# Compressed steps spread further apart in the step order of a sparse attention stage

## The chip, the cores and the metric

The kernel runs on one Trainium2 chip, on 8 NeuronCores that share nothing: each core takes two of the sixteen sequences and writes its own part of the output. A core has TensorE (PE, matrix products), VectorE (DVE), ScalarE (ACT, here mostly exponentials), GpSimd (POOL) and SyncE (SP), which run their own instruction streams and meet at semaphores. The metric is the device time of the slowest core in microseconds.

## The reference

One decoder layer: a sparse attention branch and a differential attention branch read the same projection of x, are merged by gates and projected, then a layer norm, a SwiGLU network and a second layer norm follow. The change lies in the sparse branch alone:

```python
q_rot = rope_partial(q_nsa, pos)
k_cmp = compress_blocks(k_c, ...)            # 127 compressed keys per group
v_cmp = compress_blocks(v_c, ...)
o_cmp, probs = compressed_attention(q_nsa, k_cmp, v_cmp)
idx = select_blocks(probs, S)                # top 8 of 32 blocks of 64 keys, per query and group
o_slc = selected_attention(q_rot, rope_partial(k_s, pos), v_s, idx)
o_win = window_attention(q_rot, rope_partial(k_w, pos), v_w)     # last 512 keys
gates = jax.nn.sigmoid(g_nsa)
y_a = gates[..., 0] * o_cmp + gates[..., 1] * o_slc + gates[..., 2] * o_win
```

There are 2 groups with 4 heads each, 2048 positions, and 64 channels per head. The choice of blocks is shared by the four heads of a group: it is made from the sum of their compressed probabilities.

## The kernel before

A core works through its two sequences one after the other, in stages that end with all engines waiting for each other (`end_stage`): projections (np), sparse attention (na), projections of the other branch (dp), differential attention (da), merge (mg), output projection (wo), network (ff). The stage na is the functions `pe_na`, `act_na`, `pool_na`, `dve_na`; all four walk the same list of steps, made by `nsa_steps`.

The list is made of eight units (g, Q): a group g and a block Q of 512 queries. A step is one exponential of at most 128x1024 scores, keys on the partitions. A unit with Q = 0 has 3 window and selected steps per head (12), Q = 1 has 6 (24), Q = 2 has 8 (32), Q = 3 has 10 (40). A compressed step ("cmp") is one per head and unit: 128 compressed keys by 512 queries. Since the selection of a unit needs the compressed probabilities of its four heads, the compressed steps of a unit stand among the steps of the unit before it.

Step n on the engines:
- TensorE, `scores` (L842): into two PSUM banks, one of two pairs (n mod 2), once exponential n - 2 is done. The first step of a unit with Q > 0 waits for the masks of that unit (`maskv`).
- ScalarE (L907): exponential into one of six tiles PT.
- GpSimd (L924, L928, L932): masks the edges of the tile, with affine_select (128x512 for a compressed step, 128x128 pieces for the others).
- TensorE, three steps later, `turns` and then `values` (compressed L857, others L860): in the loop, `scores(n)` comes first, then `turns` and `values` of step n - 3. The compressed product goes to bank 6, which is single: the first of a head waits until VectorE has read the last head's (`cev`). Window sums (bank 5) and selected sums (bank 4) wait likewise (`wev`, `sev`).
- VectorE, when a head's sum of a kind is complete: `close_cmp` (L959, L948, L950, L965, L967, L970: scale by the gate, and sum the probabilities in `pri`), `close_win` (L948, L950, L1003, L1005), `close_sel` (L948, L950, L1013, L1015). After the fourth compressed one comes `choose` (L975 to L988, which ends with `nsel`).

Marks on two kinds of step make TensorE transpose something in bank 7, and VectorE copy it out. `selT` transposes `nsel` (L874), and `masks` copies it four times into the query tiles (L996, sets `maskv`). `yT` transposes the finished output of two heads (L886), and `keep_y` copies it (L1021). Each transposition waits until the one before it is copied out. On VectorE, masks and keep_y of a step stand ahead of its closings.

Before the change the first unit's four compressed steps open the list, and those of the next unit stand behind the first four steps of a unit, at the places 1, 3, 5 and 7 counted from the unit's start. `selT` stands at place 12.

Of the kernel before, what the change touches and what calls it, by code (L numbers as in the profile page):

```python
# [232 lines left out]
def nsa_steps(s):  # L233


    units = [(s, g, Q) for g in range(2) for Q in range(NQ)]
    out = []

    def head_banks(u, hh):
        Q = u[2]  # L240
        d = [(4 * Q + o, 128 * o, 512, "causal") for o in range(4)]
        p = [(4 * Q - 4 + o, 0, 128 * (o + 1), "old") for o in range(4)]
        if Q == 0:
            return [[("win", d[0])], [("win", d[1]), ("win", d[3])], [("win", d[2]), ("sel", d[2])],
                    [("sel", d[1]), ("sel", d[3])], [("sel", d[0])]]
        banks = [[("win", d[0])], [("win", d[1]), ("win", d[3])], [("win", d[2]), ("win", p[1])],
                 [("win", p[2]), ("win", p[0])], [("win", p[3])]]
        banks += [[("sel", (kb, 0, 512, None))] for kb in range(4 * Q)]
        return banks + [[("sel", d[0])], [("sel", d[1]), ("sel", d[3])], [("sel", d[2])]]

    def add(segs, **more):
        out.append({"segs": segs, "width": max(x[7] + x[6] - x[5] for x in segs),
                    "masked": any(x[8] for x in segs), "unit_starts": False, "selT": None, "yT": [], **more})

    def cmp_step(u, hh):
        add([("cmp", u[1], u[2], hh, 0, 0, 512, 0, "cmp", True, True)])

    for hh in range(4):
        cmp_step(units[0], hh)
    for i, u in enumerate(units):  # L260
        base = []
        for hh in range(4):
            banks = head_banks(u, hh)
            left = {kind: sum(x[0] == kind for bank in banks for x in bank) for kind in ("win", "sel")}
            full = dict(left)
            for j in range(0, len(banks), 2):
                segs = []
                for jj, bank in enumerate(banks[j:j + 2]):
                    off = 512 * jj
                    for kind, (kb, c0, c1, mask) in bank:  # L270
                        segs.append((kind, u[1], u[2], hh, kb, c0, c1, off, mask, left[kind] == full[kind],
                                     left[kind] == 1))
                        left[kind] -= 1
                        off += c1 - c0
                base.append((hh, j + 2 >= len(banks), segs))
        for j, (hh, last, segs) in enumerate(base):
            add(segs, unit=u, unit_starts=j == 0 and u[2] > 0)
            if j < 4 and i + 1 < len(units):
                cmp_step(units[i + 1], j)
        n0 = len(out) - len(base) - (4 if i + 1 < len(units) else 0)  # L280
        if i + 1 < len(units) and units[i + 1][2]:
            out[n0 + 12]["selT"] = units[i + 1]
        ends = [n for n in range(n0, len(out)) for x in out[n]["segs"] if x[0] == "sel" and x[10]]
        out[ends[1] + 3]["yT"].append((u, 0))
        if i:
            out[n0 + 2]["yT"].append((units[i - 1], 1))
    for n, st in enumerate(out):
        st["key"] = (s, n)
    return out
# [60 lines left out]
def emit(nc, es, known):  # L350
# [473 lines left out]

    def pe_na(s):
        steps = nsa_steps(s)

        def scores(n):
# [71 lines left out]
    def act_na(s):  # L900
        steps = nsa_steps(s)
        for n, st in enumerate(steps):
            b = 2 * (n % 2)
            act.wait_ge(*at("nqk", (s, n)))
            if n >= NPT:
                act.wait_ge(*at("npv", (s, n - NPT)))
            act.activation(out=PT[n % NPT][:, 0:st["width"]],  # L907
                           in_=ps[:, b:b + 2, :].rearrange("p a b -> p (a b)")[:, 0:st["width"]], func=AF.Exp,
                           scale=0.125).then_inc(*tick("nexp", (s, n)))
        end_stage(act, "act", s, "na")  # L910

    def pool_na(s):
        steps = nsa_steps(s)
        for u in range(4):
            dp_weights(s, u)
        pool.dma_start(out=wdv[:], in_=D["wdv"], max_dma_last_dim=2048).then_inc(*land("wdv", s))
        for n, st in enumerate(steps):
            if not st["masked"]:
                continue
            pool.wait_ge(*at("nexp", (s, n)))  # L920
            for kind, g, Q, hh, kb, c0, c1, off, mask, opens, closes in st["segs"]:
                if mask == "cmp":
                    p_ = PT[n % NPT][:, off:off + 512]
                    af = pool.affine_select(out=p_, in_=p_, pattern=[[1, 512]], compare_op=ALU.is_ge, fill=0.0,  # L924
                                            base=Q * 512 - 31, channel_multiplier=-16)
                elif mask == "causal":
                    p_ = PT[n % NPT][:, off:off + 128]
                    af = pool.affine_select(out=p_, in_=p_, pattern=[[1, 128]], compare_op=ALU.is_ge, fill=0.0, base=0,  # L928
                                            channel_multiplier=-1)
                elif mask == "old":  # L930
                    p_ = PT[n % NPT][:, off + c1 - c0 - 128:off + c1 - c0]
                    af = pool.affine_select(out=p_, in_=p_, pattern=[[-1, 128]], compare_op=ALU.is_gt, fill=0.0, base=0,  # L932
                                            channel_multiplier=1)
            af.then_inc(*tick("nmask", (s, n)))
        end_stage(pool, "pool", s, "na")
# [880 lines left out]
```

## Time and profile before

| | |
|---|---|
| median of 3 runs | 2863.98 us (2861.66 to 3041.16) |
| the profiled execution | 2860.05 us |
| its span on the slowest core (core 5) | 2858.4 us; the others 2836.3 to 2858.3 |
| TensorE busy | 2520.2 us (88%) |
| VectorE busy | 1264.0 us (44%) |
| ScalarE busy | 1168.0 us (41%) |
| GpSimd busy | 789.4 us (28%) |
| exponentials of the sparse stage (L907) | 496, 438.2 us busy, 934 ns each; 114.7 us idle before them |
| chain that ended last | TensorE 68%, VectorE 12%, ScalarE 10%, issue 6% |
| granted TensorE clock, mean of core 5 | 0.949 |

Times are of one execution, recorded on each core; "busy" counts overlapping instructions once. The granted clock is a share of 2.4 GHz: 1.0 is full speed and 0.5 is 1.2 GHz. A releaser ("<-") is the instruction whose end let a waiting one start. Since stages have different limits, the shares above say little on the sparse stage. It is read from its own windows and timelines.

### The profile page before, as it was taken

The numbers are of one execution on the slowest core, as the hardware profiler recorded it, in microseconds if no ns is written. First come the engines' busy times: TensorE is split into PE (matmuls) and PEld (weight loads), VectorE is DVE, ScalarE is ACT, GpSimd is POOL, SyncE is SP. The second block draws the span as 40 slices with busy tenths as digits, with TensorE's granted clock in tenths as the row PEclk, the third lists the DMA queues.
The fourth block names the chain that finished last, engine by engine and source line by source line (L and its number), as shares of the span: only waits on it lengthen the run. The fifth ranks groups of instructions, "written<-read, shape, count | busy, mean of one in ns | idle before, by whom it ended". The sixth has DMA issues, their size and how long they took to land.

```text
span 2858.4 us, 48812 instructions; the slowest of 8 cores (2836.3 to 2858.4 us)
## 1 busy us (share of the span) xinstructions
PE 2520.2 (88%) x16544; PEld 1270.5 (44%) x16544; DVE 1264.0 (44%) x2696; ACT 1168.0 (41%) x1482; POOL 789.4 (28%) x1429
## 2 busy tenths in 40 slices
PE   4977789888899899999978777898888998999998
PEld 2445454444444444444435454444444443444443
DVE  4754544234456512222685636433444564122227
ACT  2358791366613511011534697615664144110112
POOL 1144431123203610010641444202331055001018
PEclk9969899989999999999999798999999999999999
DMA  9520003510133162051674000035002134223212
GB/s 183 67 31 2 2 2 40 71 20 9 12 74 82 50 79 37 1 78 23 154 146 60 13 2 2 5 41 82 9 9 72 11 89 70 37 30 48 38 15 118
DMA packets 177759, 136.94 MB, mean 48 GB/s; under 512 B 89328, under 2 KB 162288, under 8 KB 177008
## 3 DMA queue, kind: packets, MB, share of 16 engines
q0 software_dynamic: 159024, 70.24, 21.0%
q1 hardware_dynamic: 18496, 63.59, 7.0%
q8 instruction: 142, 2.33, 0.3%
q14 instruction: 97, 0.79, 0.1%
HBM read 183.57 MB, written 16.78 MB: 70 GB/s over the span
## 4 chain that ended last, share of the span: by engine, by line
PE 68%; DVE 12%; ACT 10%; issue 6%; DMA 2%; POOL 1%; DVEq 1%; ACTq 0%; POOLq 0%; SPq 0%
PE ps L547 12%; PE ps L1596 11%; PE ps L1565 10%; PE ps L1570 10%; ACT PT L907 7%; PE ps L1175 4%; PE ps L1161 4%; PE ps L842 3%; PE ps L1479 2%; PE ps L1145 2%; PE ps L1078 2%; PE ps L1357 2%; PE ps L1365 2%; DVE ac L1282 1%; DMA xf<-x 1%
## 5 line engine op out<-in xcount | busy, mean ns | idle before, releaser
L907 ACT ACTIVATE PT<-ps 128x1024 bf16<-128x1024 f32 (+1 forms) x496 | 438.2, 934 | 114.7 <-PE ps L842 111.2
L1610 ACT ACTIVATE sgt<-ps 128x512 bf16<-128x512 f32 x176 | 105.3, 598 | 631.2 <-PE ps L1565 631.2
L1218 ACT ACTIVATE DT<-ps 128x1024 bf16<-128x1024 f32 (+1 forms) x288 | 277.2, 979 | 178.2 <-PE ps L1145 177.7
L1565 PE MATMUL ps<-h1T,wgub 128*128 128x512 bf16 x1408 | 338.6, 384 | 10.4 <-DMA wgub<-wgu 9.7
L1634 DVE TENSOR_TENSOR AT<-ps,sgt 128x512 bf16<-128x512 f32 x176 | 121.8, 692 | 509.7 <-PE ps L1570 478.8
L1570 PE MATMUL ps<-h1T,wgub 128*128 128x512 bf16 x1408 | 334.6, 381 | 0.0
L1596 PE MATMUL ps<-WDN,AT 128*128 128x512 bf16 x1408 | 306.8, 379 | 0.0
L928 POOL TENSOR_SCALAR_AFFINE_SELECT PT<-PT 128x128 bf16<-128x128 bf16 x512 | 144.3, 304 | 294.4 <-ACT PT L907 291.0
L1161 PE MATMUL ps<-VD,DT 128*128 128x129 bf16 x2176 | 192.9, 231 | 28.3 <-DVE ac L1282 18.5
L1565 PEld LDWEIGHTS ps<-h1T,wgub 128*128 128x128 bf16 x1408 | 138.3, 99 | 177.6 <-issue 18.0
L1570 PEld LDWEIGHTS ps<-h1T,wgub 128*128 128x128 bf16 x1408 | 138.5, 98 | 168.4 <-issue 3.9
L1596 PEld LDWEIGHTS ps<-WDN,AT 128*128 128x128 bf16 x1408 | 137.1, 98 | 162.9
L842 PE MATMUL ps<-Tq,KE 96*128 96x512 bf16 (+3 forms) x640 | 182.3, 368 | 29.6 <-ACT PT L907 19.3
L860 PEld LDWEIGHTS ps<-VSW,PT 128*128 128x128 bf16 x3296 | 162.5, 102 | 86.2 <-issue 36.1
L860 PE MATMUL ps<-VSW,PT 128*128 128x65 bf16 x3296 | 183.6, 200 | 12.6 <-DVE ytmp L1003 8.1
L1547 POOL DMA_DIRECT2D wgub<-wgu x44 | 38.6, 878 | 555.9 <-PE ps L1570 441.9
L1161 PEld LDWEIGHTS ps<-VD,DT 128*128 128x128 bf16 x2176 | 140.7, 102 | 102.0 <-issue 83.5
L1175 PE MATMUL ps<-xT,mwbuf 128*128 128x512 bf16 x512 | 155.3, 408 | 15.8 <-DVE YB L1318 15.7
L547 PE MATMUL ps<-xT,wbuf 128*128 128x512 bf16 x640 | 144.4, 387 | 21.3 <-SPq L540 11.0
L547 PE MATMUL ps<-xT,dwbuf 128*128 128x512 bf16 x640 | 142.8, 387 | 2.2 <-DVEq L540 2.2
L842 PE MATMUL ps<-Tq,KW 96*128 96x512 bf16 x448 | 103.0, 334 | 32.3 <-ACT PT L907 30.0
L1479 PE MATMUL ps<-WO,MT 128*128 128x512 bf16 x512 | 118.8, 388 | 0.0
(197 smaller groups left out, 3337.1 us busy)
## 6 DMA issues: line engine op xcount, KB each, us to landing
wgub<-wgu POOLq DMA_DIRECT2D x44, 512.0 KB, 5.5
xf<-x SPq DMA_DIRECT2D x32, 512.0 KB, 5.4
z2acc<-x SPq DMA_DIRECT2D x32, 512.0 KB, 7.5
out<-z2acc SPq DMA_DIRECT2D x32, 512.0 KB, 2.8
WDN<-wdn POOLq DMA_DIRECT2D x44, 256.0 KB, 10.3
mwbuf<-wgm POOLq DMA_DIRECT2D x32, 256.0 KB, 4.5
wbuf<-wn POOLq DMA_DIRECT2D x20, 256.0 KB, 8.6
dwbuf<-wd POOLq DMA_DIRECT2D x20, 256.0 KB, 4.6
```

Of the source, the lines that this page charges most:

```text
L547: mm = pe.matmul(pb(bank)[0:width, :], lhsT=w[:, k, :], rhs=xT[:, k, tg * 512:(tg + 1) * 512], start=k == 0, stop=k == 7)
L842: mm = pe.matmul(pb(b + off // 512)[:, off % 512:off % 512 + c1 - c0], lhsT=left, rhs=right, start=True, stop=True)
L860: mm = pe.matmul(pb(acc)[:, 65 * qb:65 * qb + 65], lhsT=p_, rhs=VSW[:, kb, v0 + g, 0:65], start=opens and c == c0, stop=closes and c + 128 ...
L907: act.activation(out=PT[n % NPT][:, 0:st["width"]], in_=ps[:, b:b + 2, :].rearrange("p a b -> p (a b)")[:, 0:st["width"]], func=AF.Exp, sc ...
L928: af = pool.affine_select(out=p_, in_=p_, pattern=[[1, 128]], compare_op=ALU.is_ge, fill=0.0, base=0, channel_multiplier=-1)
L1161: mm = pe.matmul(pb(4 + i // 3)[:, i % 3 * 129:i % 3 * 129 + 129], lhsT=DT[n % NDT][:, p0:p0 + 128], rhs=VD[:, kb, st["H"], 0:129], start= ...
L1175: mm = pe.matmul(pb(7), lhsT=mwbuf[t % 4][:, k, :], rhs=xT[:, k, tg * 512:(tg + 1) * 512], start=k == 0, stop=k == 7)
L1218: act.activation(out=DT[n % NDT][:].rearrange("p (c q) -> p c q", c=2)[:, :, 0:w], in_=ps[:, b:b + 2, 0:w], func=AF.Exp, scale=0.125).then ...
L1479: mm = pe.matmul(pb(b + hf), lhsT=MT[:, kc, tt * 128:(tt + 1) * 128], rhs=WO[:, kc, hf * 512:(hf + 1) * 512], start=kc == 0, stop=kc == 7)
L1565: mm = pe.matmul(pb(b), lhsT=wgub[j % 3][:, k, 0:128], rhs=h1T[:, k, cs], start=k == 0, stop=k == 7)
L1570: mm = pe.matmul(pb(b + 1), lhsT=wgub[j % 3][:, k, 128:256], rhs=h1T[:, k, cs], start=k == 0, stop=k == 7)
L1596: mm = pe.matmul(pb(b + hf), lhsT=AT[:, jj, tt * 128:(tt + 1) * 128], rhs=WDN[:, jj, hf * 512:(hf + 1) * 512], start=jj == 0, stop=jj == 10)
```

## The change

Only `nsa_steps` changes, so only the order of steps, with the marks that hang on it.

```diff
-    for hh in range(4):
-        cmp_step(units[0], hh)
     for i, u in enumerate(units):
-        base = []
+        base, n0 = [], len(out)
...
+        after = [3, 4, 5, 6] if i == 0 else [0, 2, 4, 6] if len(base) == 12 else [0, 3, 6, 9]
         for j, (hh, last, segs) in enumerate(base):
+            if i == 0 and j < 4:
+                cmp_step(u, j)
             add(segs, unit=u, unit_starts=j == 0 and u[2] > 0)
-            if j < 4 and i + 1 < len(units):
-                cmp_step(units[i + 1], j)
-        n0 = len(out) - len(base) - (4 if i + 1 < len(units) else 0)
+            if j in after and i + 1 < len(units):
+                cmp_step(units[i + 1], after.index(j))
         if i + 1 < len(units) and units[i + 1][2]:
-            out[n0 + 12]["selT"] = units[i + 1]
+            out[n0 + (16 if i == 0 or len(base) > 12 else 12)]["selT"] = units[i + 1]
```

In a long unit (Q > 0) the next unit's compressed steps stand at places 1, 5, 9 and 13, and `selT` at 16 in place of 12. In unit (1,0) they stand at 1, 4, 7 and 10, and `selT` stays at 12. In the first unit its own compressed steps stand at 0, 2, 4 and 6, each before one of the first four other steps, and the next unit's at 8, 10, 12 and 14; `selT` stays at the seventeenth step of the list. The mark `yT` of the first two heads stands three steps behind the end of the second head's selected sum, as before: in the Q = 0 units that was the step of `selT`, and is now one or two steps ahead of it; in the Q = 1 units it is place 18, as before.

TensorE at the start of the stage (L842 with QU: compressed scores; with Tq: window, KW, and selected, KE; L857: compressed values; the last number of a name is its buffer). Before:

```order
L842 MATMUL ps<-QU_72,kcmpL_82 128x512
L842 MATMUL ps<-QU_72,kcmpH_84 128x512
L842 MATMUL ps<-QU_73,kcmpL_82 128x512
L842 MATMUL ps<-QU_73,kcmpH_84 128x512
L857 MATMUL ps<-VC_86,PT_125 128x97 x4
L842 MATMUL ps<-Tq_64,KW_78 128x512
L842 MATMUL ps<-Tq_64,KW_78 128x384
L842 MATMUL ps<-Tq_64,KW_78 128x128
L857 MATMUL ps<-VC_86,PT_126 128x97 x4
```

And of the change:

```order
L842 MATMUL ps<-QU_72,kcmpL_82 128x512
L842 MATMUL ps<-Tq_64,KW_78 128x512
L842 MATMUL ps<-Tq_64,KW_78 128x384
L842 MATMUL ps<-Tq_64,KW_78 128x128
L842 MATMUL ps<-QU_72,kcmpH_84 128x512
L842 MATMUL ps<-Tq_64,KW_78 128x256
L842 MATMUL ps<-Tq_64,KE_76 128x256
L842 MATMUL ps<-Tq_64,KE_76 128x384
L842 MATMUL ps<-Tq_64,KE_76 128x128
L857 MATMUL ps<-VC_86,PT_125 128x97 x4
L842 MATMUL ps<-QU_73,kcmpL_82 128x512
L860 MATMUL ps<-VSW,PT_126 128x65 x8
```

The first compressed values still come after four steps of scores, but the second compressed values no longer follow them directly.

VectorE in unit (0,1), from the end of the selection (nsel) on. Before, with the closing of the first head's selected sum, the masks, and the closings of the second head up to the output's copy:

```order
L988 TENSOR_SCALAR nsel<-pn 128x128
L948 RECIPROCAL r_139<-ps 128x4
L950 TENSOR_TENSOR rg_141<-r_139,GT 128x4
L1013 TENSOR_TENSOR ytmp<-ps,rg_141 128x256
L1015 TENSOR_TENSOR ybf_134<-ysum_132,ytmp 128x4x64
L996 COPY Tq_64<-ps 32x512
L996 COPY Tq_65<-ps 32x512
L996 COPY Tq_66<-ps 32x512
L996 COPY Tq_67<-ps 32x512
L948 RECIPROCAL r_138<-ps 128x4
L950 TENSOR_TENSOR rg_140<-r_138,GT 128x4
L1003 TENSOR_TENSOR ytmp<-ps,rg_140 128x256
```

And of the change, where the selected sum that is closed in between is the second head's:

```order
L988 TENSOR_SCALAR nsel<-pn 128x128
L948 RECIPROCAL r_139<-ps 128x4
L950 TENSOR_TENSOR rg_141<-r_139,GT 128x4
L1013 TENSOR_TENSOR ytmp<-ps,rg_141 128x256
L1015 TENSOR_TENSOR ybf_134<-ysum_132,ytmp 128x4x64
L996 COPY Tq_64<-ps 32x512
L996 COPY Tq_65<-ps 32x512
L996 COPY Tq_66<-ps 32x512
L996 COPY Tq_67<-ps 32x512
L1021 COPY YA<-ps 128x512
```

The output's copy, which stood eight instructions further down, now follows the masks directly.

## Rows read from the trace of the kernel before

**Rows 1.** ScalarE's timeline: start, length, instruction, count, idle time before and its releaser.

```profile
265.75 1.51 ACT L907 ACTIVATE PT<-ps 128x1024 bf16<-128x1024 f32 x2 [0.40 <-PE ps L842]
...
274.40 9.38 ACT L907 ACTIVATE PT<-ps 128x1024 bf16<-128x1024 f32 x10 [0.19 <-PE ps L842]
```

**Rows 2.** Windows: length, busy of PE, PEld, DVE, ACT, POOL, clock, DMA, GB/s.

```profile
156.60:190.30 33.70, 21.10 (x148) 11.71 (x149) 19.30 (x75) 15.02 (x21) 16.49 (x44) 0.51 0.58 63
190.30:222.70 32.40, 27.07 (x285) 17.06 (x283) 20.54 (x74) 24.88 (x28) 15.52 (x50) 0.78 0.01 2
222.70:260.00 37.30, 29.61 (x365) 18.84 (x362) 19.68 (x71) 32.33 (x36) 15.99 (x53) 0.95 0.01 2
260.00:303.10 43.10, 34.48 (x441) 22.03 (x437) 14.96 (x50) 39.78 (x44) 15.18 (x53) 1.00 0.01 2
303.10:328.70 25.60, 14.77 (x148) 9.28 (x145) 17.11 (x64) 12.49 (x16) 12.36 (x39) 0.71 0.00 1
...
396.20:434.40 38.20, 32.21 (x426) 21.08 (x422) 10.64 (x34) 37.52 (x40) 12.53 (x48) 1.00 0.01 2
```

**Rows 3.** TensorE's timeline in unit (0,2), columns as in rows 1.

```profile
231.56 0.59 PE L842 MATMUL ps<-Tq,KE 96*128 96x512 bf16 x2
234.32 0.33 PE L857 MATMUL ps<-VC,PT 128*128 128x97 bf16 x4 [2.17 <-DVE ysum L967]
```

**Rows 4.** The same timeline in unit (0,3).

```profile
270.65 0.33 PE L857 MATMUL ps<-VC,PT 128*128 128x97 bf16 x4 [1.22 <-DVE ysum L967]
```

**Rows 5.** TensorE's waits, whole span: total us, times, longest.

```profile
PE ps L857 <- DVE ysum L967: 42.8, 39, 2.3
...
PE ps L886 <- DVE Tq L996: 9.6, 4, 2.4
```

**Rows 6.** VectorE's timeline, unit (0,2): fourth compressed closing to the end of choose.

```profile
234.76 0.16 DVE L959 TENSOR_SCALAR d<-ps 128x4 f32<-128x4 f32 x1 [0.39 <-PE ps L857]
...
235.31 0.17 DVE L950 TENSOR_TENSOR rg<-r,GT 128x4 f32<-128x4 f32 x1
...
236.61 0.29 DVE L975 TENSOR_TENSOR pri<-pri,selvalid 128x128 f32<-128x128 f32 x1
...
238.38 0.23 DVE L988 TENSOR_SCALAR nsel<-pn 128x128 bf16<-128x128 f32 x1
```

**Rows 7.** TensorE's timeline in a regular stretch of unit (0,3).

```profile
285.57 0.35 PE L860 MATMUL ps<-VSW,PT 128*128 128x65 bf16 x6
286.05 0.59 PE L842 MATMUL ps<-Tq,KE 96*128 96x512 bf16 x2
286.48 0.41 PE L860 MATMUL ps<-VSW,PT 128*128 128x65 bf16 x8
...
288.40 0.39 PE L886 MATMUL ps<-ident,ybf 128*128 128x128 bf16 x4
```

**Rows 8.** VectorE's timeline, unit (0,2): a selected closing, then the masks.

```profile
238.83 0.18 DVE L948 RECIPROCAL r<-ps 128x4 f32<-128x4 f32 x1 [0.22 <-PE ps L860]
...
240.38 1.41 DVE L996 COPY Tq<-ps 32x512 bf16<-32x512 bf16 x4
```

**Rows 9.** VectorE's waits from 160 to 187 us: total, times, longest.

```profile
DVE d L959 <- PE ps L857: 9.9, 6, 6.4
```

**Rows 10.** TensorE's timeline at the end of unit (0,0).

```profile
185.47 0.61 PE L874 MATMUL ps<-ident,nsel 128*32 128x128 bf16 x4
188.48 0.59 PE L886 MATMUL ps<-ident,ybf 128*128 128x128 bf16 x4 [2.41 <-DVE Tq L996]
...
189.10 1.04 PE L842 MATMUL ps<-Tq,KW 96*128 96x512 bf16 x3
```

**Rows 11.** VectorE's timeline in unit (1,0).

```profile
307.42 0.57 DVE L950 TENSOR_TENSOR rg<-r,GT 128x4 f32<-128x4 f32 x1
...
316.50 0.16 DVE L959 TENSOR_SCALAR d<-ps 128x4 f32<-128x4 f32 x1 [0.54 <-PE ps L857]
```

## Prediction

> **What bounds the kernel now.** I read the windows of the attention stage first, then ScalarE's timeline, TensorE's timeline, VectorE's timeline, and the waits. The stage runs from about 155 to 435 us in the first sequence and again from 1560 to 1838 us. In its regular stretches ScalarE's exponentials set the pace: ten steps take 9.38 + 0.19 = 9.57 us, 0.957 us each [rows 1]. A compressed step has half the width, but a pair of one compressed and one wide step takes 1.51 + 0.40 = 1.91 us [rows 1], as long as two wide ones: the next wide scores wait for the wide exponential two steps earlier. So a compressed step costs a whole slot wherever it stands, and moving it gains nothing by itself. What can be won is the time by which a unit (one group and one Q block) exceeds its steps times 0.957.
>
> In the first sequence the units (g, Q) take, from the windows [rows 2]: (0,0) 33.7 us for 20 steps, 14.6 over; (0,1) 32.4 for 28, 5.6 over, at a mean granted clock of 0.78, since it begins at the low clock of the first unit; (0,2) 37.3 for 36, 2.8 over; (0,3) 43.1 for 44, 1.0 over; (1,0) 25.6 for 16, 10.3 over. The last unit, which holds no compressed steps, takes 38.2 for 40, none over. So the excess stands beside compressed steps. (1,1) and (1,2) repeat (0,1) and (0,2).
>
> Two things make it. In the long units TensorE waits once for about 2.17 us in the middle of a step, for VectorE to have emptied bank 6 after the previous head's compressed step [rows 3]; in (0,3) it is 1.22 us [rows 4]. In all it waited 42.8 us for that line, 39 times [rows 5]. In the two Q = 0 units VectorE itself is nearly without a break: every head closes a window, a selected and a compressed sum there.
>
> **The change, part by part.** No instruction is added or removed. On TensorE, ScalarE and GpSimd compressed steps trade places with others; on VectorE the closings follow. No DMA moves: those of the stage are issued before its first step. There are four effects.
>
> *1. The stall on bank 6 goes.* In (0,2) the third compressed closing stands behind the first window closing on VectorE, and the fourth head's values wait for it. With three other steps between compressed ones instead of one, two slots (1.9 us) more lie between such closings, and the wait was 2.17 us in a place where a window closing also stood between. I take it as gone in (0,1), (0,2), (0,3), (1,1), (1,2). In (0,3), which has no selection behind it, that is the whole excess: 0.9 us gained.
>
> *2. A new wait, for the selection.* The fourth compressed step moves from place 7 to place 13 of a long unit, but the transposes of the selection only from 12 to 16: five slots between become three. From the end of the fourth head's values (234.32 + 0.33) to the selection's last instruction (238.38 + 0.23) VectorE needs 3.96 us, with no other closing in between [rows 3, 6]. TensorE comes to the transposes in the third slot after those values: in a regular stretch from 285.57 + 0.35 to 288.40, 2.5 us [rows 7]. So it will wait 1.5 us. Behind it stand the values of that step and the scores of the next; ScalarE has one exponential's cover and then idles. Price of such a stall: 1.22 us of waiting went with 1.0 us of excess, 2.17 with 2.8 (it brought down the clock too: 0.95 over (0,2), 1.00 over (0,3)) [rows 2 to 4]. For 1.5 I take 1.5. So (0,2) and (1,2) go from 2.8 to 1.5, a gain of 1.3 each (bounds: 1.8 if the wait costs 1.0, 0 if it costs 2.8).
>
> In the Q = 1 units a second wait follows. The transposes of the finished output stand only two steps behind the selection's, share its bank, and wait until the masks are copied. VectorE first closes the second head's selected sum and then copies four masks: 238.83 to 240.38 + 1.41, 2.96 us [rows 8]. TensorE gets there after a transpose, two values and two scores, about 2.0 us (0.43 to 0.48 us each) [rows 7]. So 0.9 us more waiting, against the 2.17 us wait and some short ones that go. Bounds of the gain: 1.3 as in (0,2), a loss of 1; I take 0.4 each.
>
> *3. Unit (0,0).* VectorE's order of work up to the masks holds the same closings, but the eight compressed ones no longer stand in a row. Before, each of them waits for TensorE and TensorE for it. Of VectorE's 9.9 us of waiting here 6.4 lie before the first closing, which hangs on GpSimd's start and stays; 3.5 remain, in five waits of 0.7 [rows 9]. One of them (between the first two) stays: 2.8 gained. The output's transposes now come two steps ahead of the selection's: 0.4 us of copying moves in front of the masks, but the transposes and values that TensorE did behind the masks, 188.48 to 189.10, no longer stand before the next unit's scores [rows 10]: 0.6 gained. Sum 3.0 (bounds 0.5, if half the idle time reappears elsewhere, and 5).
>
> *4. Unit (1,0).* The same with less to win: the one long gap on VectorE is 0.54 us before the last compressed closing [rows 11], with some of 0.17 to 0.3 about 0.8; minus 0.4, plus 0.6: 1.0 gained (bounds 0 and 2).
>
> The Trainium skill, page "SBUF — State Buffer", section "SBUF: two separate sides", says that VectorE instructions with two SBUF inputs and GpSimd instructions lock one port pair for a whole instruction. The trace agrees: the same 128x4 product takes 0.17 us or 0.57 [rows 6, 11]. It speaks against this change, since the chain of the selection is made of such instructions and now has three slots instead of five to hide in; the sum by it is that of the slower rival below.
>
> **The sum.** Per sequence 3.0 + 0.4 + 1.3 + 0.9 + 1.0 + 0.4 + 1.3 = 8.3 us; two sequences 16.6. The profiled execution took 2860.05 us (its span 2858.4): 2843.5. The median shown is 3.9 us above it, so 2847.5, and I say 2848.
>
> **Rivals.**
>
> *The waits just move (no visible change).* The selection's wait costs as much as the old one, 2.8, in all four units, and the Q = 1 units lose 1 each. Then per sequence 3.0 + 0.9 + 1.0 - 2 = 2.9, in all 6 us: 2858. For it: the clock fell after every wait of 2.17 us. Against: the new wait is shorter.
>
> *Slower: the selection's chain meets GpSimd.* Six of its instructions and the closing's have two SBUF inputs. If each meets one 0.4 us delay as in 0.57 against 0.17 [rows 6, 11], 2.4 us are added and the wait is 3.9. At the old wait's price per us (1.3) that costs 5.1 instead of 2.8, a loss of 2.3 in four units, and with the second wait 1 more in two: 11.2 lost, 4.9 gained, 6.3 a sequence: 2864 + 13 = 2877. It decides once the wait in these four units is over about 2.7 us (1.3 x 2.7 is 3.5, and four times 0.7 with the 2 us of the second waits uses up the 4.9 gained). This is what the rule of the Trainium skill's page "SBUF — State Buffer" would make of the new place. Against: the chain of 3.96 us was measured while GpSimd was masking window steps too.
>
> *Everything goes.* All 42.8 us of waiting for bank 6 [rows 5] and the masks' 9.6 [rows 5] vanish and nothing comes in their place: 2864 - 52 = 2812. Against: VectorE's work bounds the Q = 0 units, and the distance of 2.5 us is short of 3.96.
>
> **How the numbers follow.** The forecast (2838 to 2857) has 0.60, the moved waits (up to 2866) 0.22, the slower one 0.12, everything gone 0.06. Leaving out half of the last and the upper part of the third gives the range 2834 to 2867. About 2% (57 us) is what a measurement of this kernel can tell from no change. No case reaches it; for what I overlook I leave 0.02 on each side, 0.96 within.
>
> **What would show it.** In the profile after: the row "PE ps L857 <- DVE ysum L967" falls from 42.8 us to under 20. A new row of TensorE waiting at the selection's transposes (L874) for nsel stands at about 8 x 1.5 = 12 us, and waits at L886 for the masks near places 16 to 18 of the Q = 1 units. (0,3) takes 42.2 us, (0,2) 36.0, (0,0) 30.7, (1,0) 24.6, and (0,1) and (1,1) stay. Step 2 is wrong if L874 waits under 0.5 or over 2.5 us each; step 3 if (0,0) still takes over 33 us. The forecast as a whole is wrong if the time is above 2866 or under 2834.

## The result, and the profile after

The changed kernel takes 2847.43 us (median of 6 runs) against 2861.74 us (6 runs) of the kernel before on the same chip: ratio 0.9946, 95% interval 0.9931 to 0.9962. A second comparison on another occasion gave 0.9943 (0.9925 to 0.9962). The prediction was 2848 us, within 2% of before, and both held. Runs in which one die was disturbed by a lower clock are left out of every ratio here, and since too few then remain of e2, e5, e7, e8 and e9, these five have no ratio and are judged by the lengths of their units.

Here are the windows of the changed kernel, unit by unit (slowest core, now core 3, first sequence; columns as in rows 2).

```profile
158.70:189.60 30.90, 19.34 (x145) 11.12 (x146) 19.67 (x76) 14.69 (x20) 16.07 (x43) 0.56 0.61 69
189.60:221.50 31.90, 25.78 (x285) 16.78 (x283) 19.53 (x73) 24.79 (x29) 15.15 (x50) 0.81 0.01 2
221.50:257.50 36.00, 28.09 (x364) 18.29 (x361) 19.62 (x71) 32.06 (x36) 15.52 (x53) 1.00 0.01 2
257.50:299.30 41.80, 34.34 (x441) 22.29 (x437) 14.25 (x50) 39.69 (x45) 15.26 (x53) 1.00 0.01 2
299.30:323.70 24.40, 14.33 (x148) 8.87 (x146) 17.25 (x65) 12.56 (x17) 11.97 (x39) 0.74 0.00 1
...
391.90:430.10 38.20, 32.22 (x425) 21.09 (x421) 10.64 (x34) 37.49 (x40) 12.52 (x48) 1.00 0.01 2
```

Against [rows 2], (0,0) went from 33.7 to 30.9 us, (0,2) from 37.3 to 36.0, (0,3) from 43.1 to 41.8, (1,0) from 25.6 to 24.4; (0,1) is 31.9 for 32.4, and the last unit is unchanged at 38.2.

One core's windows depend on where its clock fell. So the table gives means over the eight cores, each unit counted from its first exponential to that of the next. The rows come from each core's timeline of L907.

| us, sequence 1 / sequence 2 | (0,0) | (0,1) | (0,2) | (0,3) | (1,0) | (1,1) | (1,2) | (1,3) | both stages |
|---|---|---|---|---|---|---|---|---|---|
| before | 33.7 / 33.7 | 31.3 / 30.7 | 37.3 / 37.3 | 43.2 / 42.8 | 25.6 / 25.7 | 30.6 / 31.1 | 37.4 / 37.2 | 38.1 / 38.3 | 554.0 |
| after | 30.8 / 31.0 | 31.0 / 30.8 | 36.6 / 36.3 | 41.8 / 42.1 | 24.4 / 24.6 | 30.9 / 31.3 | 36.2 / 37.4 | 38.1 / 38.3 | 541.6 |

The stages give 12.4 of the 14.3 us; the rest is within what the intervals leave open (0.0015 of 2862 is 4 us). The page's row of the exponentials tells the same: 108.3 us idle before them, 114.7 before.

```profile
L907 ACT ACTIVATE PT<-ps 128x1024 bf16<-128x1024 f32 (+2 forms) x496 | 436.7, 932 | 108.3 <-PE ps L842 104.1
```

TensorE's waits of the changed kernel, whole span (total, times, longest), to be set beside [rows 5]:

```profile
PE ps L874 <- DVE r L948: 23.7, 12, 2.8
...
PE ps L857 <- DVE ysum L967: 10.2, 12, 1.9
PE ps L842 <- DVE Tq L996: 8.1, 4, 2.1
...
PE ps L886 <- DVE Tq L996: 1.8, 3, 1.0
```

The wait for bank 6 (L857) fell from 42.8 us to 10.2. Most of what fell came back under other names. L874, the transposes of the selection, is new with 23.7 us. (The releaser is called r L948, since on VectorE that instruction starts before the last one of the selection has ended; it is `nsel` that is waited for.) The wait for the masks, 9.6 us at L886 before, now stands at L842, the next unit's first scores, with 8.1.

Here is TensorE's timeline in unit (0,2) of the changed kernel: the fourth head's compressed values, and the transposes three slots later.

```profile
236.16 0.34 PE L857 MATMUL ps<-VC,PT 128*128 128x97 bf16 x4
236.64 0.59 PE L842 MATMUL ps<-Tq,KE 96*128 96x512 bf16 x2
...
238.55 0.49 PE L842 MATMUL ps<-Tq,KE 96*128 96x384 bf16 x3
240.59 0.38 PE L874 MATMUL ps<-ident,nsel 128*32 128x128 bf16 x4 [1.55 <-DVE r L948]
```

The values no longer wait ([rows 3] have 2.17 us in front of them), and the transposes wait 1.55 us. VectorE's chain between them is the one of [rows 6]:

```profile
236.60 0.16 DVE L959 TENSOR_SCALAR d<-ps 128x4 f32<-128x4 f32 x1
...
240.11 0.23 DVE L988 TENSOR_SCALAR nsel<-pn 128x128 bf16<-128x128 f32 x1
```

From 236.50 to 240.34 it takes 3.84 us, for 3.96 forecast. And in (0,1) the second wait stands where it was expected, at the output's transposes behind the masks:

```profile
210.00 0.38 PE L874 MATMUL ps<-ident,nsel 128*32 128x128 bf16 x4 [1.51 <-DVE r L948]
...
212.75 0.58 PE L886 MATMUL ps<-ident,ybf 128*128 128x128 bf16 x4 [1.02 <-DVE Tq L996]
213.13 0.64 PE L860 MATMUL ps<-VSW,PT 128*128 128x65 bf16 x8
```

The last row's 0.64 us, for 0.41 at full clock, shows a price that can come on top: on this core the granted clock fell to half at 211.8 us, behind the first wait and as the second began, and stayed there until 218.6.

```profile
211.85:218.50 6.65, 5.75 (x51) 3.91 (x52) 3.02 (x11) 4.26 (x5) 2.87 (x11) 0.50 0.02 4
```

It need not come. Cores 0 and 1 had the same two waits in this unit (1.5 and 1.02 us), and their clock stayed at full behind them.

VectorE's waits in (0,0), from 158 to 188 us, are three instead of the six of [rows 9]; the first one, 6.4 us, stays:

```profile
DVE d L959 <- PE ps L857: 7.9, 3, 6.4
```

### The profile page after: what moved, and what is told of

The parts are those of the page before. It is cut to its first block, busy times and chain, and to the rows that moved or that the text cites. A ratio compares the mean times of both kernels' runs of the same rounds, so it can differ in the third digit from the quotient of the medians.

```text
span 2845.6 us, 48812 instructions; the slowest of 8 cores (2837.0 to 2845.6 us)
## 1 busy us (share of the span) xinstructions
PE 2509.9 (88%) x16544; PEld 1270.3 (45%) x16544; DVE 1260.7 (44%) x2696; ACT 1164.1 (41%) x1482; POOL 785.8 (28%) x1429
## 4 chain that ended last, share of the span: by engine, by line
PE 67%; DVE 11%; ACT 11%; issue 6%; DMA 3%; POOL 1%; DVEq 1%; ACTq 0%; POOLq 0%; SPq 0%
PE ps L547 12%; PE ps L1596 11%; PE ps L1565 10%; PE ps L1570 10%; ACT PT L907 8%; PE ps L1161 4%; PE ps L1175 3%; PE ps L842 3%; PE ps L1479 2%; PE ps L1145 2%; PE ps L1078 2%; PE ps L1365 2%; PE ps L1357 2%; DVE ac L1282 1%; DMA xf<-x 1%
## 5 line engine op out<-in xcount | busy, mean ns | idle before, releaser
L907 ACT ACTIVATE PT<-ps 128x1024 bf16<-128x1024 f32 (+2 forms) x496 | 436.7, 932 | 108.3 <-PE ps L842 104.1
L1161 PE MATMUL ps<-VD,DT 128*128 128x129 bf16 x2176 | 189.6, 228 | 29.5 <-DVE ac L1282 19.4
L842 PE MATMUL ps<-Tq,KE 96*128 96x512 bf16 (+3 forms) x640 | 182.5, 368 | 34.7 <-ACT PT L907 25.2
L1175 PE MATMUL ps<-xT,mwbuf 128*128 128x512 bf16 x512 | 149.2, 395 | 16.3 <-DVE YB L1318 16.2
L842 PE MATMUL ps<-Tq,KW 96*128 96x512 bf16 x448 | 105.2, 340 | 40.4 <-ACT PT L907 30.6
```

Of the source, the lines that this page charges most:

```text
L842: mm = pe.matmul(pb(b + off // 512)[:, off % 512:off % 512 + c1 - c0], lhsT=left, rhs=right, start=True, stop=True)
L907: act.activation(out=PT[n % NPT][:, 0:st["width"]], in_=ps[:, b:b + 2, :].rearrange("p a b -> p (a b)")[:, 0:st["width"]], func=AF.Exp, sc ...
L1161: mm = pe.matmul(pb(4 + i // 3)[:, i % 3 * 129:i % 3 * 129 + 129], lhsT=DT[n % NDT][:, p0:p0 + 128], rhs=VD[:, kb, st["H"], 0:129], start= ...
L1175: mm = pe.matmul(pb(7), lhsT=mwbuf[t % 4][:, k, :], rhs=xT[:, k, tg * 512:(tg + 1) * 512], start=k == 0, stop=k == 7)
```

## The experiments

### One part at a time

e1_first_only keeps the new order in (0,0) alone:

```diff
-        after = [3, 4, 5, 6] if i == 0 else [0, 2, 4, 6] if len(base) == 12 else [0, 3, 6, 9]
+        after = [3, 4, 5, 6] if i == 0 else [0, 1, 2, 3]
...
-            out[n0 + (16 if i == 0 or len(base) > 12 else 12)]["selT"] = units[i + 1]
+            out[n0 + (16 if i == 0 else 12)]["selT"] = units[i + 1]
```

> Only the first unit (0,0) has the new order; everything behind it is as before. Theory (VectorE's idle time between the compressed closings is what the new order uses): (0,0) falls from 33.6 us to about 30.9 in both sequences, (0,1) to (1,3) stay within 0.5 us, the time falls by 5.5 us, ratio about 0.998. Rival (the gain of (0,0) is only shifted, since VectorE's backlog is carried into (0,1)): (0,1) gets longer by as much, ratio 1.000. The earlier row shows the wait for nsel in (0,0) of 2.5 us in the changed kernel; it stays here.

Measured: ratio 0.9984 (0.9969 to 0.9999). (0,0) takes 30.9 and 31.1 us, the units behind it 31.0 / 30.8, 37.7 / 37.3 and 43.2 / 42.8, and both stages 548.8 for 554.0. The gain of 2.7 us a sequence stays; nothing is given back in (0,1).

e2_long_only keeps it in the units with Q > 0 alone:

```diff
+        if i == 0:
+            for hh in range(4):
+                cmp_step(u, hh)
-        after = [3, 4, 5, 6] if i == 0 else [0, 2, 4, 6] if len(base) == 12 else [0, 3, 6, 9]
+        after = [0, 3, 6, 9] if len(base) > 12 else [0, 1, 2, 3]
...
-            if i == 0 and j < 4:
-                cmp_step(u, j)
```

> Only the long units (Q > 0) have the new order and the later selT; (0,0) and (1,0) are as before. Theory (the 2.17 us stall on bank 6 goes, a 1.5 us wait for nsel comes): waits for bank 6 in the long units vanish, four waits at L874 of about 1.55 us per sequence less the two of the Q = 0 units, (0,3) 43.0 to 41.9, (0,2) and (1,2) 37.3 to 36.5, (0,1) and (1,1) change by less than 1 us. The time falls by 4 to 7 us, ratio 0.998. Rival (the long units give nothing, all of the gain stands in the Q = 0 units): ratio 1.000, (0,2) and (1,2) at 37 or more.

Measured: the stages take 549.9 us: (0,3) 41.8 and 42.1, (0,2) 36.6 and 35.8, (1,2) 36.6 and 37.7, (0,1) 31.2 and 31.3, (1,1) 30.9 and 31.3, and (0,0) stays at 33.7 and 33.5. The Q = 2 units are 36.7 in the mean for 36.5 forecast; the rival's 37 is reached by one of the four. Its lines stand one further down. The eight waits for the selection are there and those for bank 6 are more than halved (the rest stand in the Q = 0 units):

```profile
PE ps L858 <- DVE ysum L968: 18.9, 18, 2.1
PE ps L875 <- DVE r L949: 13.2, 8, 1.9
```

The parts add up: 5.2 us from the first, 4.1 from the second, and 2.3 from (1,0) make 11.6, against 12.4 for all. The last of them is read from the changed kernel itself (25.65 to 24.5 twice); no run has (1,0) alone.

### The distance of the selection

e3_select_later and e4_select_sooner change the place of `selT` alone, in the changed kernel:

```diff
-            out[n0 + (16 if i == 0 or len(base) > 12 else 12)]["selT"] = units[i + 1]
+            out[n0 + {12: 16 if i == 0 else 12, 24: 20, 32: 18}[len(base)]]["selT"] = units[i + 1]
```

```diff
+            out[n0 + {12: 16 if i == 0 else 12, 24: 14, 32: 14}[len(base)]]["selT"] = units[i + 1]
```

> The changed kernel with selT two slots later in Q = 2 units (place 18) and four later in Q = 1 units (place 20, behind the output's transposes at 18). Theory (the wait at L874 is only distance: 2.5 us of slots against 3.96 us of VectorE's chain): the waits of 1.5 us at L874 and of 1.0 us at L886 in long units vanish, (0,2) and (1,2) fall to 34.8 us, (0,1) and (1,1) to about 28.5, the clock stays full in them. Gain over the changed kernel 2 x (1.8 + 1.6 + 2 x 2) about 13 us: 2834 us, ratio 0.990. Rival (VectorE is late as such, and the wait comes back at the start of the next unit or at the next closing): ratio 0.994 as for the changed kernel, with new waits at L842 for Tq or at L860 for ytmp in the long units.

> The changed kernel with selT two slots sooner in all units with Q > 0 (place 14, directly behind the fourth compressed step). Theory: the wait at L874 grows by two slots to about 3.4 us in the eight long-unit cases; the 1.0 us wait at L886 in Q = 1 units goes. At 1.0 to 1.3 us of time per us of wait the Q = 2 units take 2.0 to 2.5 us more (38.5 to 39), the Q = 1 units about 1 to 1.5 more; in all 12 to 16 us over the changed kernel: about 2862, ratio 1.000. It prices the wait and tells whether the rival in which the new wait exceeds the old one would have been slower. Rival (ScalarE has cover for a longer wait, the price per us is well under 1): ratio 0.996 or less.

Measured: later gives 0.9887 (0.9844 to 0.9929), its profiled execution took 2826.18 us, and the stages 525.7 us. Sooner gives 0.9999 (0.9981 to 1.0017), and 557.7. TensorE's waits, first of the later one, then of the sooner one:

```profile
PE ps L874 <- DVE r L948: 10.5, 4, 2.8
```

```profile
PE ps L874 <- DVE nsel L988: 29.0, 8, 4.0
PE ps L874 <- DVE r L948: 10.5, 4, 2.8
```

Each has the four waits of the Q = 0 units, 10.5 us. The eight others, 13.2 us in the changed kernel (23.7 - 10.5), are zero in the one and 29.0 in the other. Place 18 (20 in the Q = 1 units) does without a wait for the selection, as in (0,1) of the later one; but just ahead of it stands another:

```profile
210.46 0.38 PE L886 MATMUL ps<-ident,ybf 128*128 128x128 bf16 x4 [0.88 <-DVE ybf L1015]
...
212.13 0.40 PE L874 MATMUL ps<-ident,nsel 128*32 128x128 bf16 x4
```

This is the output's transpose, for which VectorE has to close the second head's selected sum first, and it comes to that only behind the selection. It stands in all eight long units with a selection: 0.9, 1.3, 1.6 and 1.5 us where Q = 1, 0.3 to 0.6 where Q = 2. In the sum over the kernel:

```profile
PE ps L886 <- DVE ybf L1015: 10.6, 10, 1.9
```

In the changed kernel this row has 3.7 us in 2 waits, those at the ends of the stages. So 13.2 us of waiting went and 6.9 came, and the rival is right in part: something does come back, though less, and far from all. The theory had the Q = 2 units at 34.8 us and they take 34.6 to 34.9; it had the Q = 1 units at about 28.5 and they take 28.8 to 29.1, still 2 us over 28 x 0.957 = 26.8. In all 13 us were forecast and the stages gave 15.9. e9_output_later, below, takes up this wait.

Here are (0,1) and (0,2) of the later one, and (0,2) of the sooner one:

```profile
189.10:217.50 28.40, 22.45 (x282) 14.84 (x283) 19.38 (x73) 24.44 (x28) 15.12 (x50) 0.96 0.01 2
217.50:252.30 34.80, 27.82 (x362) 18.20 (x362) 19.40 (x70) 32.09 (x36) 15.85 (x53) 1.00 0.01 2
```

```profile
219.50:258.20 38.70, 29.12 (x360) 19.12 (x361) 19.52 (x70) 32.17 (x36) 15.80 (x53) 0.96 0.01 2
```

The sooner one is slower than the changed kernel by 16.1 us in the stages, and so gives back all that the change had won (557.7 against 554.0 of before). The Q = 2 units take 38.7 to 39.1, as forecast; the Q = 1 units take 1.6 to 1.9 more than in the changed kernel, for 1 to 1.5. The rival, a price well under 1 us per us of wait, falls.

### VectorE in the Q = 0 units

```diff
-            dve.tensor_tensor(out=ysum[Q % 2][:, hh], in0=ysum[Q % 2][:, hh], in1=ytmp[:], op=ALU.add).then_inc(
-                *tick("nsm", (k1, "w")))
-            dve.wait_ge(*at("nsm", (k1, "w")))
+            if Q:
+                dve.tensor_tensor(out=ysum[Q % 2][:, hh], in0=ysum[Q % 2][:, hh], in1=ytmp[:], op=ALU.add).then_inc(
+                    *tick("nsm", (k1, "w")))
+                dve.wait_ge(*at("nsm", (k1, "w")))
```

> The changed kernel, in which close_win leaves out the addition of the window sum (L1005) in the two Q = 0 units, so that the output lacks the window part there. It takes about 0.6 us off each of four closings per unit, three of them ahead of the masks. Theory (VectorE's queue sets the length of the Q = 0 units): (0,0) 30.9 to 29.1 or less, (1,0) 24.5 to 22.7 or less; the long units stay. Rival (TensorE's and ScalarE's loop or GpSimd's masks set it, VectorE only waits in step): both within 0.5 us of the changed kernel.

Measured: (0,0) 29.6 and 29.5 us for 30.8 and 31.0, (1,0) 23.2 and 23.4 for 24.4 and 24.6. That is 1.2 to 1.5 us, and 1.8 was forecast. The window of (1,0) on its slowest core:

```profile
294.50:317.70 23.20, 14.31 (x150) 8.90 (x146) 16.09 (x62) 12.55 (x17) 12.08 (x39) 0.75 0.00 1
```

The rival, that TensorE, ScalarE or GpSimd set the pace, falls: an instruction taken from VectorE alone shortened both units. Three instructions of 0.55 us (start to start) ahead of the masks make 1.65 us, so about three quarters of what VectorE saved reached the unit's length. Where the rest stays was not followed.

e6_reorder moves work to behind the masks:

```diff
+        after = [3, 4, 5, 6] if i == 0 else [0, 1, 3, 4] if len(base) == 12 else [0, 3, 6, 9]
...
+            out[n0 + {12: 16 if i == 0 else 11, 24: 20, 32: 18}[len(base)]]["selT"] = units[i + 1]
...
-        out[ends[1] + 3]["yT"].append((u, 0))
+        out[ends[1] + (4 if i and len(base) == 12 else 3)]["yT"].append((u, 0))
```

> e3_select_later with another order in unit (1,0): the next unit's compressed steps at places 1, 3, 6 and 8 in place of 1, 4, 7 and 10, selT at 11 in place of 12, and the output's transposes one step later (13), behind the next unit's first scores. Theory (what bounds (1,0) is the VectorE work that stands ahead of the masks, and this takes one window closing of 1.55 us from in front of it and ends the selection sooner): (1,0) 24.5 to 21.5 to 23 us, (1,1) gets longer by at most 1 us since VectorE carries a backlog into it; 2 to 5 us less than e3_select_later, about 2823 us, ratio 0.987. Rival (the compressed closings close together bring back the waits for bank 6, as before the change, 25.6 us): (1,0) at 25 or more.

Measured: (1,0) 22.8 us in both sequences, as the theory has it. But (1,1) takes 30.2 and 30.5, for 29.1 and 28.9 of e3_select_later: 1.4 us more in the mean, where at most 1 was forecast. The stages take 524.8 us for 525.7, so 0.9 less in place of 2 to 5, and the ratio is 0.9899 (0.9882 to 0.9917). Here the windows of (1,0) and (1,1):

```profile
292.50:315.40 22.90, 14.25 (x143) 8.76 (x140) 16.09 (x60) 12.67 (x17) 11.94 (x39) 0.75 0.00 1
315.40:346.40 31.00, 25.35 (x290) 16.57 (x288) 21.24 (x78) 24.76 (x28) 15.52 (x50) 0.86 0.01 2
```

The same unit (1,1) of e3_select_later:

```profile
318.60:347.50 28.90, 22.58 (x282) 14.89 (x283) 19.67 (x73) 24.40 (x28) 15.09 (x50) 0.95 0.01 3
```

VectorE's busy time fell in (1,0) (16.09 us, 17.25 in the changed kernel) and grew in (1,1) (21.24 for 19.67). So work that was moved behind the masks was mostly paid for in the next unit. That VectorE's work over both units bounds the pair is argued and not shown: the granted clock of (1,1) is lower too, 0.86 for 0.95 in these windows, and this run does not tell the one from the other.

### GpSimd and the selection's chain

```diff
+        if u[2]:
+            for st in out[n0:]:
+                st["masked"] = False
```

> The changed kernel, in which GpSimd leaves out all its masks of probabilities in the long units (the results there are unmasked); the Q = 0 units are as they were. It tells what GpSimd costs the chain of the selection. Theory (the chain of 3.9 to 4.3 us is VectorE's own, GpSimd lengthens it by little): the waits at L874 in long units go from 1.51 to 1.91 us to 1.4 to 1.55 us, and the single long instructions of the chain (L970, L985 of 0.35 to 0.40 us in place of 0.28) become regular. Rival (GpSimd's hold of the shared port is a large part of the wait): the waits fall below 1.0 us.

Measured: GpSimd did nothing in the long units, and TensorE's waits for the selection stayed 23.3 us in all:

```profile
216.80:254.00 37.20, 29.00 (x361) 19.32 (x361) 18.69 (x70) 32.15 (x37) 0.00 (x0) 0.95 0.01 2
```

```profile
PE ps L877 <- DVE r L951: 23.3, 12, 2.8
```

The row L877 here is L874 there (its lines stand three further down). Of the single waits, on one core, those in the Q = 1 units went from 1.51, 1.57, 1.78 and 1.91 us to 1.45, 1.45, 1.63 and 1.82; those in the Q = 2 units stayed (1.55, 1.55, 1.55, 1.84 before; 1.55, 1.54, 1.55, 1.83 here). So GpSimd's share of the wait is 0 to 0.15 us. The slower rival of the prediction, which had 2.4 us of it, falls. The theory holds in the main; its bound of 1.55 us does not, since the second sequence keeps waits of 1.63 to 1.83.

The single delays themselves do hang on GpSimd. In the kernel before, the product of 0.57 us in [rows 11] starts at 307.42 us, while a mask of 128x512 runs from 307.36 to 307.96, and ends just behind it. In the long units of the changed kernel two such products a core and sequence take 0.52 us, and some additions of the chain (L970) take 0.31 to 0.40 us; here none of the products takes over 0.3 us and every one of those additions takes 0.28 (core 3 in both). A product that starts in a mask of 128x128 takes 0.17 to 0.29 us in the kernel before, so the delay is about what is left of the mask, and few instructions of the chain meet a long one.

### What a compressed step costs beside a narrow one

```diff
+        after = [5, 9, 19, 29] if i == 3 else [3, 4, 5, 6] if i == 0 else ...
```

> The changed kernel, with the compressed steps in unit (0,3) behind the steps 6, 10, 20 and 30 of its own 40 (in place of 1, 4, 7 and 10): three of them then stand beside a step of width 768, the last of a head, in place of one. Theory of the prediction (a compressed step costs a whole slot of 0.957 us wherever it stands): (0,3) stays at 41.8 us (42.1 in the second sequence). Rival (two narrow steps side by side cost less, 0.26 us per such pair, as the changed kernel's rows at 268 to 270.6 us suggest: three slots in 2.61 us): (0,3) falls by 0.5 us to 41.3.

Measured: (0,3) 41.3 and 41.5 us, for 41.8 and 42.1. The rival holds. In ScalarE's timeline the eleven exponentials of a head with the compressed step next to the narrow one take 9.94 + 0.32 = 10.26 us:

```profile
266.74 9.94 ACT L907 ACTIVATE PT<-ps 128x1024 bf16<-128x1024 f32 x11 [0.32 <-PE ps L842]
277.00 9.94 ACT L907 ACTIVATE PT<-ps 128x1024 bf16<-128x1024 f32 x11 [0.32 <-PE ps L842]
```

Eleven slots of 0.957 are 10.53. So 0.27 us less. In the changed kernel one of the four compressed steps already stands so in (0,3), and one in each Q = 2 unit; in the kernel before none does.

### The versions with a later selection, on one chip

Three kernels ran on one chip: the changed one, e3_select_later, and e3_select_later with the edit of e8_adjacent.

> The changed kernel once more, beside the next two on one chip, so that their times can be set against it and not only against the kernel before. Ratio 0.994 to 0.996.

> e3_select_later once more. The theory (the wait for the selection was distance alone) wants ratio 0.988 to 0.990 and 15 to 17 us less than the changed kernel, the difference of the sparse stages (541.6 to 525.7 us for both sequences). Rival (the stages behind give part of it back): 10 us or less.

> e3_select_later with the compressed steps of unit (0,3) beside the narrow last steps of heads, as in e8_adjacent: (0,3) 41.3 us and 41.5, so 1 us less than e3_select_later in all, ratio 0.988. The rival (the two edits meet somewhere) would show as (1,0) longer than 24.5.

Measured: 0.9943 (0.9925 to 0.9962), 0.9886 (0.9817 to 0.9955), and 0.9884 (0.9814 to 0.9953); the stages take 541.8, 526.3 and 525.8 us. Both versions with the later selection take less than before, by intervals that leave out 1 though within 2%. The ratio of e3_select_later is 0.0057 below the changed kernel's, about 16 us, its median 14 us below (2830.4 against 2844.3), and the stages say 15.5; but the intervals overlap, so it is the stages that carry this. The rival of 10 us or less falls. The last edit shows in its unit (41.3 and 41.5); in the sum it gave 0.5 us, for 1 forecast.

### The output's transposes

e9_output_later is f2_later_adjacent with the selection of the Q = 1 units at place 18 instead of 20 and the output's transposes of the long units four steps later:

```diff
-            out[n0 + {12: 16 if i == 0 else 12, 24: 20, 32: 18}[len(base)]]["selT"] = units[i + 1]
+            out[n0 + {12: 16 if i == 0 else 12, 24: 18, 32: 18}[len(base)]]["selT"] = units[i + 1]
...
-        out[ends[1] + 3]["yT"].append((u, 0))
+        out[ends[1] + (3 if len(base) == 12 else 7)]["yT"].append((u, 0))
```

> f2_later_adjacent with the output's transposes (yT) of a long unit's first two heads four steps later, and selT at place 18 in the Q = 1 units too. e3_select_later and f2_later_adjacent still show waits of TensorE at these transposes for the end of the second head's selected closing (L886 for ybf, 0.9 to 1.55 us in each Q = 1 unit, 0.35 to 0.6 in each Q = 2 unit): VectorE reaches that closing late, behind the selection. Theory (it is distance again): those eight waits vanish, (0,1) and (1,1) go from 28.9 to about 27.4 us, (0,2) and (1,2) from 34.7 to 34.3; both stages from 525.8 to about 518, ratio 0.985 to 0.987. Rival (VectorE is late as such in the Q = 1 units, so the wait moves to the transposes of the selection, to the masks or to the next closing): (0,1) and (1,1) stay over 28.3 us and other waits appear.

Measured: the stages take 518.8 us for 525.8, the lowest of all, with (0,1) and (1,1) at 27.8, 27.8, 27.9 and 28.1 and (0,2) and (1,2) at 34.2 to 34.4. TensorE's waits:

```profile
PE ps L874 <- DVE r L948: 10.4, 4, 2.8
...
PE ps L886 <- DVE ybf L1015: 3.7, 2, 1.9
```

The eight waits are gone and none took their place. The theory holds; the Q = 1 units stay 0.5 us above the forecast 27.4. Of the two windows of (0,1) and (0,2), the first begins at the low clock that it takes over from (0,0) (0.91 in its mean), which may be that half us; the second is 34.4 us long for 36 x 0.957 = 34.5, with nothing over.

```profile
190.50:218.60 28.10, 23.48 (x285) 15.43 (x283) 19.46 (x73) 24.62 (x29) 15.15 (x50) 0.91 0.01 2
218.60:253.00 34.40, 28.23 (x364) 18.39 (x361) 19.47 (x70) 32.06 (x37) 15.85 (x53) 1.00 0.01 2
```

For the whole kernel there is no ratio. The profiled execution took 2834.4 us beside 2867.58 of before on that chip (median of 7). Those 33 us fit the 35.2 of the stages (554.0 to 518.8), but one execution is no interval, and whether this version is faster than the other two with a later selection rests on the stages alone. Since two marks moved, the run does not tell what each of them gave.

It also gives the floor against which a wait is to be priced: 34.3 us for a Q = 2 unit of the new order. In the order of before no compressed step stands beside a narrow one, so its floor is the plain count of slots, 36 x 0.957 = 34.5 and, for (0,3), 44 x 0.957 = 42.1.

| | TensorE's wait, us | unit, us | over the floor | per us of wait |
|---|---|---|---|---|
| before, (0,3), sequence 1 | 1.22 | 43.2 | 1.1 | 0.9 |
| before, Q = 2 | 2.17 | 37.3 | 2.8 | 1.3 |
| changed kernel, Q = 2 | 1.62 | 36.6 | 2.3 | 1.4 |
| e4_select_sooner, Q = 2 | 3.43 | 38.9 | 4.6 | 1.3 |

(Means over the four units where Q = 2; the waits are those of one core. Before has a second, short wait of 0.3 to 0.4 us in most of these units, so its 1.3 is a little high.) Where the clock stays at full, as in (0,2) of the changed kernel on its slowest core (1.00), 1.55 us of wait cost 36.0 - 34.4 = 1.6 us (34.4 is (0,2) in the window of e9_output_later). On core 0 the same wait, 1.55 us too, went with a clock of 0.95 and a unit of 37.2 us, 2.8 over:

```profile
219.86:257.03 37.17, 29.41 (x364) 19.11 (x361) 19.55 (x70) 32.12 (x36) 15.90 (x53) 0.95 0.01 2
```

So a wait costs about its own length at full clock, and up to twice that where the clock falls behind it (37.9 us for a wait of 1.84, at 0.91). How often it falls differs: of the four Q = 2 units on the eight cores, the clock stayed at 1.00 in 5 of 32 before, in 10 of 32 in the changed kernel, in none of e4_select_sooner, and in all 32 of e3_select_later and of e9_output_later.

## Why the prediction was right, point by point

Its time, 2848 us, is within 1 us of the measured one; its sum was not as good. It had 16.6 us, the stages gave 12.4, and 14.3 +- 4 was measured. That the times agree to 1 us is luck in part: the gain was put 2 us too high, and it was taken from a median of 2863.98, which the further runs put at 2861.74.

- **The stall on bank 6 goes.** Right: 42.8 us fell to 10.2 (under 20 was forecast), none of it in a long unit. (0,3) gained 1.4 / 0.7 us for 0.9 forecast. Of each 0.27 us is the narrow neighbour's (e8), which was not in the sum, so the wait itself was worth 1.1 / 0.5; the wait of sequence 2 was only 0.68 us long.
- **The new wait is 1.5 us.** Right in the first sequence, 1.51 to 1.57. In the second it was 1.55 to 1.91, so 1.66 in the mean over the eight. e3 and e4 show that it is distance, slots against VectorE's chain, and e7 that the chain is VectorE's own.
- **What a wait of 1.5 us costs.** This is the step that failed: "For 1.5 I take 1.5." The table in the section before has 1.4 us per us, so 2.3 for the mean wait of the Q = 2 units. I had drawn a line through 1.0 for 1.22 and 2.8 for 2.17. Both points hold, but the first is a unit whose clock stayed full, and the second a mean over cores on most of which it fell. At full clock the forecast is right (1.6 us for 1.55), but the clock fell in 22 of 32 cases behind this shorter wait too, and the line had left most of that out. The rival's 1.3 us per us was the better figure. So (0,2) gained 0.7 and 1.0 and (1,2) 1.2 and -0.2 (the core by core fall of the clock is in these, and about a quarter of a us each from the narrow neighbour) instead of 1.3 each: 2.5 us less than forecast over both sequences.
- **A second wait in the Q = 1 units.** Right in place, but its size (1.02 us for 0.9) came in one of the four units of the slowest core; the others had 0.42, 0.38 and none, 1.8 us in all for 3.6. The gain forecast, 0.4 each, was a small loss or none: 0.3, -0.1, -0.3, -0.2. Of the forecast sum 1.9 us are missing here. So it was not the second wait that was longer than forecast. The units take 3.1 us more than those of e9_output_later (31.0 for 27.9) at lower clocks (0.86 to 0.88 in the mean over the cores, for 0.92 to 0.94), which points at the price again; no run separates it.
- **(0,0) and (1,0).** 2.9 / 2.7 us for 3.0, and 1.2 / 1.1 for 1.0. The way there was partly another. VectorE's waits for TensorE in (0,0) fell from 9.9 to 7.9 us, not to 7.1, and the masks wait was not saved but moved. Missing in the prediction are the waits at L874 in the Q = 0 units, 2.5 to 2.8 us each and 10.5 in all. They seem to cost nothing of their own, since VectorE was the one that everything waited for there: in e6_reorder this wait is longer in (1,0) (2.8 us for 2.5) and the unit 1.6 us shorter. No run moved it alone; but whoever counted on 12 us at L874, as the last part of the prediction did, found 23.7 (13.2 of it in the eight units meant).
- **"A compressed step costs a whole slot wherever it stands."** True beside wide steps; beside a step of width 768 it costs 0.27 us less (e8). In the changed kernel one of four stands so by chance in (0,3), (0,2) and (1,2). In the first sequence that is most of the 0.4 us by which (0,3) fell below the forecast 42.2; in the second it takes 42.1.
- **The rivals.** "Everything goes" fell, since the selection's wait came. "The waits just move" had the wait at its old price of 2.8, too much for 1.62 us, though it was right that the clock still falls; its ground, that it fell after every wait of 2.17 us, holds on the core that was read and fails in 5 of 32 cases over all cores. It had 6 us in all, and the stages gained 12.4. "Slower" had its mechanism wrong (e7), and the chain has five instructions with two inputs in SBUF rather than six (L950, L970, L975, L978 and L985), so by its own terms it had 2.0 us and not 2.4. As for the wait from which the change loses, e4 had 3.4 to 4.0, and its stages are 3.7 us longer than those of before, its ratio 0.9999. By the rival's own arithmetic without the second wait (which e4 does not have) the balance lies at (2.8 + 4.9 / 4) / 1.3 = 3.1 us; a straight line from the changed kernel (1.66 us, 12.4 gained) to e4 (3.6 us, 3.7 lost) puts it at 3.2. So its price was sound.

## What to carry to other kernels

When a step is spread out to relieve one chain, count the slots left between its last part and whoever needs the result, and compare them with the chain's measured length: here 2.5 us against 3.9 gave back four fifths of what the spreading had won in the Q = 2 units (2.3 of 2.8 us) and all of it in the Q = 1 units. Then go on to the next consumer behind the same chain: moving the selection's transposes by two to four slots took 15.5 us off the stages, moving the output's as well (and the selection's of the Q = 1 units again) another 7. Price a wait in a pipelined loop against the same unit without it, and mind which neighbours its steps have in the two orders. In this loop a wait cost about its length at full clock and 1.3 to 1.4 times that in the mean over cores on which the clock could fall.

## What the runs showed that was not expected

The mask work of GpSimd beside VectorE's chain, which by single instructions (0.57 us for 0.17, [rows 6, 11]) looked dangerous, was worth 0.15 us at most in the sum. The cost of a wait per us, clock included, hardly depends on its length: 1.4 at 1.62 us, 1.3 at 2.17 and 3.43. The same wait of 1.55 us left the clock of some cores at full and went with a lower one on others. And a compressed step next to a narrow one costs 0.27 us less than a slot.
